# Expert weights sent as whole matrices of 4 MB into pairs of ring slots

**Profile.** One profiled execution on the slowest core, in us unless ns is written; L12 is line 12 of the kernel. 1 busy time (PEld: TensorE's weight loads), 2 busy tenths in 40 slices (PEclk: granted clock), 3 DMA queues, 4 the chain that ended last, 5 costly groups with the idle time before them and its releaser, 6 DMA issues.

```text
span 2169.5 us, 23007 instructions
## 1 busy us (share of the span) xinstructions
PE 1827.0 (84%) x9806; PEld 1118.0 (52%) x9806; DVE 669.6 (31%) x1390; ACT 325.3 (15%) x668; POOL 70.5 (3%) x82
## 2 busy tenths in 40 slices
PE   7999789999998999998998888888999755565555
PEld 4557578788886456656443222224577522222222
DVE  3874265187832024523111011113232200000002
ACT  4101230100101123311110000003232100000001
POOL 0001210000000000000000000000040000000000
PEclk8999999999998975797999999999999888878888
DMA  9488225567536110021999999995322599999996
GB/s 410 205 367 330 78 83 228 195 271 286 223 121 255 70 54 1 1 78 64 429 428 427 428 428 428 427 426 217 121 112 78 218 428 427 427 427 427 427 427 260
DMA packets 42150, 582.37 MB, mean 268 GB/s; under 512 B 4672, under 2 KB 4928, under 8 KB 6080
## 3 DMA queue, kind: packets, MB, share of 16 engines
q1 hardware_dynamic: 42048, 580.90, 64.7%
HBM read 579.83 MB, written 1.05 MB: 268 GB/s over the span
## 4 chain that ended last, share of the span: by engine, by line
PE 60%; DMA 32%; DVE 4%; ACT 2%; issue 1%; POOL 1%; SPq 0%; DVEq 0%; ACTq 0%; POOLq 0%
PE banks L622 41%; DMA ring<-in_experts_dram 31%; PE banks L1145 6%; PE banks L1166 3%; PE banks L920 3%; PE banks L531 2%; PE banks L967 1%; PE banks L607 1%; DMA ring<-in_weights_dram 1%; DVE ring L1783 1%; DVE banks L1817 1%; PE banks L582 0%; PE banks L594 0%; PE banks L1233 0%; DVE hT L1855 0%
## 5 line engine op out<-in xcount | busy, mean ns | idle before, releaser
L1145 PE MATMUL banks<-ring,arena 128*32 128x256 f32 (+1 forms) x3072 | 398.6, 524 | 175.2 <-DMA ring<-in_experts_dram 173.4
L622 PE MATMUL banks<-hT,ring 128*128 128x256 f32 (+2 forms) x1776 | 407.4, 391 | 14.1 <-ACT hT L1401 12.2
L622 PEld LDWEIGHTS banks<-hT,ring 128*128 128x128 f32 (+1 forms) x1776 | 336.4, 190 | 84.6 <-issue 40.5
L1145 PEld LDWEIGHTS banks<-ring,arena 128*32 128x32 f32 (+1 forms) x3072 | 145.7, 134 | 426.0 <-DMA ring<-in_experts_dram 243.5
L1783 DVE SCALAR_TENSOR_TENSOR ring<-ring,sil_c 128x512 f32<-128x512 f32 x336 | 242.6, 750 | 7.9
L1166 PE MATMUL banks<-ring,arena 128*32 128x256 f32 (+1 forms) x1536 | 185.8, 486 | 67.0 <-DMA ring<-in_experts_dram 50.9
L2361 DVE TENSOR_TENSOR arena<-arena,banks 128x512 f32<-128x512 f32 (+1 forms) x32 | 17.7, 554 | 543.1 <-PE banks L1145 543.1
L622 PE MATMUL banks<-ring,hT 128*128 128x512 f32 (+1 forms) x448 | 176.1, 553 | 3.3 <-DVE arena L1992 3.3
L622 PE MATMUL banks<-arena,ring 128*128 128x256 f32 (+2 forms) x656 | 170.8, 421 | 2.7 <-POOL arena L2492 1.6
L622 PE MATMUL banks<-arena 128*128 128x64 f32 (+3 forms) x736 | 142.3, 354 | 23.8 <-POOL arena L2486 16.0
L1166 PEld LDWEIGHTS banks<-ring,arena 128*32 128x32 f32 (+1 forms) x1536 | 69.6, 126 | 166.7 <-issue 78.8
(11 more groups left out here) (279 smaller groups left out, 1135.9 us busy)
## 6 DMA issues: line engine op xcount, KB each, us to landing
ring<-in_experts_dram SPq DMA_DIRECT2D x192, 2048.0 KB, 30.5
ring<-in_weights_dram SPq DMA_DIRECT2D x73, 2048.0 KB, 11.5
ring<-in_weights_dram SPq DMA_DIRECT2D x8, 1408.0 KB, 7.3
ring<-in_weights_dram SPq DMA_DIRECT2D x2, 1152.0 KB, 26.5
cT<-in_ctx_dram SPq DMA_DIRECT2D x2, 1024.0 KB, 7.5
ring<-in_weights_dram SPq DMA_DIRECT2D x2, 1024.0 KB, 15.4
ring<-in_weights_dram SPq DMA_DIRECT2D x1, 1536.0 KB, 28.3
xT<-in_x_dram SPq DMA_DIRECT2D x1, 1024.0 KB, 7.1
```

Source lines behind the costliest of these rows:

```text
L622: ins = mm(dst, a, b, start=(i == 0), stop=(i == len(terms) - 1))
L1145: ins = mm(banks[M * q:M * q + M, which, 0:W], xc[:, 4 * half + k, :], w[:, k, W * q:W * q + W], start=(half == 0 and k == 0), stop=(half ...
```

**Starting point.**

- median of 3 runs: 2170.63 us (2169.23 to 2170.95)
- the profiled execution: 2171.23 us, span 2169.5 us
- PE busy: 1827.0 us, 84% of the span
- DVE, ACT, POOL busy: 31%, 15%, 3%
- DMA: 582.37 MB, mean 268 GB/s; transfers of the program 64.7% of 16 engines' span
- mean granted TensorE clock: 0.915
- chain that ended last: PE 60%, DMA 32% (31% expert weights)

**Reference program.**

```python
def expert_choice_ffn(h, w_router, w1, w3, w2):
    cap = EC_FACTOR * n_tok // N_EXPERTS            # 2 * 256 // 16 = 32
    aff = softmax(einsum('bnd,de->bne', h, w_router))
    gate, idx = lax.top_k(swapaxes(aff, 1, 2), cap)
    xs = h[idx]                                     # 16 experts x 32 tokens x 1024
    a = einsum('becd,edf->becf', xs, w1)            # w1, w3: 1024 x 1024 for each expert
    b = einsum('becd,edf->becf', xs, w3)
    y = einsum('becf,efd->becd', silu(a) * b, w2) * gate[..., None]
    return zeros((n_tok, d)).at[idx].add(y)
```

**Change tried.** The host lays the experts' weights out as whole matrices: for each expert and matrix 128 partitions of 8192 float32, 32 KB, where it had been two halves of 16 KB. A matrix goes to a pair of adjacent slots, (0,1), (2,3) or (4,5), by its place modulo three; the two halves keep their names, but the transfer is issued with the odd name, after the releases of both, and both halves wait for the semaphore of the even slot. Slot 6 takes no expert weights; the first block behind each change of use, `ekv` and `ock`, starts there. The matmuls, their order and the releases on `experts_pe` are the same.

```diff
--- before.py
+++ after.py
@@ -178,8 +178,8 @@
 
     parts = []
     for a in (w["exp_w1_2"], w["exp_w3_2"], w["exp_w2_2"]):
-        parts.append(a.reshape(DEPTH2, E, 2, 4, P, FF).transpose(0, 1, 2, 4, 3, 5).reshape(DEPTH2, E, 2, P, 4 * FF))
-    return np.stack(parts, axis=2).reshape(DEPTH2, E, 6, P, 4 * FF)
+        parts.append(a.reshape(DEPTH2, E, KD, P, FF).transpose(0, 1, 3, 2, 4).reshape(DEPTH2, E, P, KD * FF))
+    return np.stack(parts, axis=2)
 
 
 def vector_columns(w):
@@ -456,19 +456,23 @@
             blocks.append((name, cols, src))
             at += P * cols
         index = {name: i for i, (name, _, _) in enumerate(blocks)}
+        names = [name for name, _, _ in blocks]
         place, before, landed = {}, {}, {}
         holder, turns = [None] * SLOTS, [0] * SLOTS
         late = 0
         for i, (name, _, _) in enumerate(blocks):
             if i < index["ekv"]:
                 s = i % EARLY
+            elif name[0] == "x":
+                s = int(name.split("_")[1]) % 6
             else:
-                if name == "ekv":
-                    late = EARLY - i
+                if name in ("ekv", "ock"):
+                    late = SLOTS - 1 - i
                 s = (i + late) % SLOTS
             place[name], before[name] = s, holder[s]
             holder[s] = name
-            turns[s] += 1
+            if name[0] != "x" or s % 2 == 0:
+                turns[s] += 1
             landed[name] = 16 * turns[s]
         last_job = {}
 
@@ -488,6 +492,8 @@
 
         def arrives(name):
 
+            if name[0] == "x" and place[name] % 2:
+                return arrived[place[name] - 1], landed[names[index[name] - 1]]
             return arrived[place[name]], landed[name]
 
         def slot(name, width):
@@ -1301,9 +1307,12 @@
         def _(eng):
             def load(name):
                 _, cols, src = blocks[index[name]]
+                s = place[name]
+                if name[0] == "x" and s % 2:
+                    l, i = name[1:].split("_")
+                    eng.dma_start(flat(ring[:, s - 1:s + 1, :]), t["experts"][int(l), int(i) // 6, s // 2]).then_inc(arrived[s - 1], 16)
                 if name[0] == "x":
-                    l, i = name[1:].split("_")
-                    cols, src = 4096, t["experts"][int(l), int(i) // 6, int(i) % 6]
+                    return
                 eng.dma_start(ring[:, place[name], 0:cols], src).then_inc(arrived[place[name]], 16)
 
             def release(name):
@@ -1325,7 +1334,6 @@
             eng.dma_start(vec[:], t["vectors"]).then_inc(flag("vectors_in"), 16)
             eng.dma_start(flat(cT[:]), t["ctx"]).then_inc(flag("ctx_in"), 16)
             eng.dma_start(flat(xT[:]), t["x"]).then_inc(flag("x_in"), 16)
-            names = [name for name, _, _ in blocks]
             for name in names[:4]:
                 load(name)
             eng.dma_start(phase[:], t["const_ret"]).then_inc(flag("ret_consts_in"), 16)
```

**Effect.** New time over old: 1.005, so close to no change.

The changed kernel takes 2181.11 us (median of 6 runs, 2179.25 to 2182.29) where the kernel before takes 2170.06 in the same session. The ratio is 1.005, with a 95% interval of 1.0037 to 1.0063: slower by 11 us. Forecast were 2183 us, 12.5 us slower by the sum.

What follows compares the result with a forecast made beforehand. Two stretches of some 440 us were bound by transfers, PE binding the rest. Layer 0's 7.9 plus layer 1's 4.6 us gave 12.5 us over the profiled 2171.23; 2183 us for the median, range 2174 to 2193.

Steps and rivals of the forecast that it cites:

- Start of the stream: First late weight issue waits for all of w1: 3.49 us later in layer 0, 1.78 in layer 1.
- Volume: One more half to come after PE begins the experts, 90 instead of 89: 4.9 us lost per layer.
- Rate: In the expert streams, 32 KB rows save 11 ns per row avoided: 4.0 us back per layer, bounds 0 and 8.
- rival with no gain from long rows: Rows of 32 KB move no faster in the expert streams, 8.0 us not given back: 2191 us; chance 0.18.
- larger gain from fewer arrivals: Half as many arrivals in the expert streams, perhaps a doubled fixed part per row: 2167 to 2179 us; chance 0.13.
- Tail: PE's work after each layer's last arrivals grows with whole matrices: 3.5 us in layer 0, 1.9 in layer 1.
- rival of a falling clock: Longer PE waits lower the clock in layer 0's experts, lengthening its tail: 2190 to 2200 us; chance 0.09.
- faster rival: A fixed cost per transfer is exposed in the stream, 90 fewer transfers give it back: 2165 us; chance 0.04.
- ring's margin: Slots are released in time, so three pairs suffice: 12 us left in mid-stream, 6 us in the first experts.
- signs: Expected in the trace: first late issues at 7.2 and 3.8 us, arrival spacing 9.77 us (9.86 without cheaper rows).
- three signs of a wrong forecast: Plateau rate over 432 GB/s, half-clock matmuls in layer 0's experts, or DMA share below 1 in mid-stream.

Runs made afterwards that it cites:

- e2: Changed kernel, but each matrix goes as two 2 MB transfers with 16 KB rows, both issued once both slots are released; 2183.01 us, ratio 1.006.
- e1: Changed kernel's six slots, but the old 2 MB half transfers, each with its own release and arrival; 2179.28 us, ratio 1.004.
- e3: Changed kernel with one transfer per matrix, but two rows of 16 KB per partition from two halves in HBM; 2189.25 us, ratio 1.0082.
- e6: Changed kernel, but the last two matrices (w3, w2) of each layer go as two halves; 2176.57 us, ratio 1.0031.
- e5: Changed kernel, but each layer's fourth matrix, the first sent after PE has begun, goes as two halves; 2177.77 us, ratio 1.004.
- e4: Changed kernel, but seven slots filled with halves first, the eighth half alone, then 42 whole matrices, the last two as halves; 2168.57 us, ratio 0.9993.
- e7: Like e3, one transfer per matrix, but four rows of 8 KB per partition; 2201.61 us, ratio 1.0146.
- e8: e4's mix, but halves in seven slots up to half 22 (layer 0) or 8 (layer 1), whole matrices until half 90; 2164.17 us, ratio 0.9976.
- e10: e8 unaltered, run again beside the changed kernel; 2165.32 us, ratio 0.9979.

**Why the prediction was right.**

Against its own steps:

- **Start of the stream** (3.5 and 1.8 us): SP's first late issue moved by 3.49 and 1.80; e2 over e1 has 3.5 in the stage of layer 0 and, with the clock taken out, 1.8 in layer 1.
- **Volume** (4.9 each): e1, alone, 4.7 in both layers once its last matmuls' clock is taken out.
- **Rate** (4.0 back per layer, bounds 0 and 8): 3.3 and 3.4 us against e3. The mechanism, a price per row, is the right one; its size was 9.3 ns and not 11. That the 11 came so near is luck: the window of 607:616 holds only 340 rows, and the same working gives about -2 ns with 607.5:616.5 (376 packets less 32, 101.0%) and 21 with 606.5:615.5 (350 less 32, 95.0%). The rival with no gain from long rows is out by e3 (its 2191 us are e3's time), and so is the larger gain from fewer arrivals. The 3.5 us of layer 0 that this rival wanted back are not lost at each arrival: by the landings before, 1.5 us are one late half at the stream's restart (6.41 us after the one before it) and 1.55 one in mid-stream (6.44 us, at 1286), and the changed kernel has such a late arrival in mid-stream too (11.03 us, at 1298). What makes them late was not tried.
- **Tail** (3.5 and 1.9): w2 starts 10.14 us after w3's arrival (10.19 forecast) in layer 0, and takes 5.29 us after its own in layer 1 (5.4, a choice between 3.7 and 6.9). In the stages e3 over e2 gives 3.1 and 1.9, and e6 takes 2.7 and 1.5 back. So volume, rate and tail were all put a little too high, and the misses cancel: in layer 0 the measured terms give 3.5 + 4.7 - 3.3 + 3.1 = 8.0, as the stage has it.
- **The rival of a falling clock** had its first half right: in layer 0, 1.00 became 0.95 between 1060 and 1400 us, with longer waits at each whole matrix. In mid-stream that fell into time that PE has to spare. It cost nothing in the two profiles of the changed kernel, where w3 and w2 of the last expert ran at the full clock; that is luck too, since e5's profile caught a fall in the last w3, 1.6 us.
- **The faster rival** (a fixed cost of each transfer exposed) did not come: 96 fewer transfers with equal rows (e3 against e2) gave nothing back, +4.9 us in the stages instead, which is the tail term of 5.4 less half a microsecond. The fit that the prediction quotes from the Trainium skill ("DMA: Bandwidth & Descriptors", "Anatomy of one DMA") is for transfers issued by GpSimd; SP issues them here.
- **The ring's margin** is the step that was wrong. It said 6 us in the first experts; it is 2.6. The forecast was not hurt, since 2.6 is still a margin, but e4 and e5 took a stream without gaps for granted (e4 but for 2 us) and missed in layer 0. The working had looked at the late experts and not at the very first refills, where SP waits for w3 and w2 of the first expert.
- **The signs.** The first late issue (7.17 and 3.78 us for 7.2 and 3.8), the last w2 of layer 0 (32 rows, 0.46 us after its arrival) and the early matrices of layer 1 came as said. The spacing did not serve: 9.77 us were to mean cheaper rows and 9.86 no cheaper ones, but 9.86 had the two late halves in it, and the beats are 9.71 and 9.79. And one of the three signs of a wrong forecast did appear, matmuls at the lower clock in layer 0 (the w3 at 1248.44 took 8.52 us for 7.09). It was a poor sign, since slower matmuls cost time only where PE is not waiting for weights anyway.

The medians differ by 11.1 and 12.5 us (in the first and in the last session), the stages by 12.9 and 13.3.

**What to carry to other kernels.**

When a stretch is bound by a transfer stream, larger pieces change four things at once: how much must be used before the stream restarts, how much fits ahead of it, what each byte costs, and how much work is left after the last arrival. Price the first, second and fourth from the piece's size and the third from the row's length; only the third favours large pieces. Keep small pieces at both ends of the stream and large ones between: here this turned 11 us of loss into 5 of gain. And where the ring gets shallower, look at the first refills: here they had 2.6 us to spare, and mid-stream, by the prediction's working, 12.

**What the runs showed of the hardware.**

- A row of a transfer is one packet at 8, 16 and 32 KB, and costs 9.2 to 9.3 ns beside its bytes (e3, e7); the stream ran at 421, 428 and 431 GB/s.
- The first transfer after a pause lands 7.6 to 7.8 us after its issue with 2 MB (before, e1, e2), 7.1 to 7.3 where the 2 MB are taken out of a whole matrix (e4, e5, e8, e10), and 13.5 to 13.9 with 4 MB. So the second 2 MB take some 6 us where a stream takes 4.9. That goes with the restart and not with the size: in e2 two halves issued 0.37 us apart land 6.0 us apart. The line of the changed kernel's first late transfer:

```profile
DMA to landing us min/median/max: 13.5/13.5/13.5
```

- In layer 0 the granted clock was 1.00 where PE waited some 1.2 us at each half, and 0.95 in the mean where the longer waits, at a matrix, were 2.2 to 2.6 us. The two levels are 1.2 and 2.4 GHz, so part of those matmuls ran at the lower one.
